# Level factors of a chunked recurrence: the lower product moved to GpSimd, score blocks of 128 rows, and another order on VectorE

## The edit

GpSimd computes the product of the lower halves (`flo = dlo * klo`), with a semaphore `l_lowk` of its own; VectorE keeps the upper one. Within a turn VectorE's order was differences, put, split, products; it becomes split, put, differences, product. The matmuls of a level take the whole chunk of 128 tokens as weights (16 of 64 moving columns instead of 32 of 32), the last level and the diagonal are computed in the same full form, and the puts cover 128 partitions instead of twice 64. The results of all levels alternate no longer between two PSUM banks; each level fills banks 0 and 1, half by half.

```diff
@@ def pe_level(pe, lev):
             if lev < LEVELS:
-                pe.wait_ge(l_fac, 2 * lev + 2)
+                pe.wait_ge(l_fac, lev + 1)
+                pe.wait_ge(l_lowk, lev + 1)
             for cc in range(TB):
                 for hd in range(HH):
-                    at, u = cc * P, HH * cc + hd
-                    if lev < LEVELS - 1:
-                        if u == 0 and lev >= 2:
-                            pe.wait_ge(l_put, 2 * (lev - 1))
-                        for b in range(2):
-                            f = qk[:, lev % 2, hd, at + HB * b:at + HB * (b + 1)]
-                            upper = f.rearrange("p (b two n) -> p b two n", two=2, n=1 << lev)[:, :, 1, :]
-                            mm = nc.tensor.matmul(aux[HB * b:HB * (b + 1), lev % 2, u * HB // 2:(u + 1) * HB // 2], f,
-                                                  upper, start=True, stop=True)
...
+                    if lev < LEVELS:
+                        f = qk[:, lev % 2, hd, cc * P:(cc + 1) * P]
+                        upper = f.rearrange("p (b two n) -> p b two n", two=2, n=1 << lev)[:, :, 1, :]
+                        if cc % 2 == 0 and hd == 0 and lev:
+                            pe.wait_ge(l_put, 2 * lev - 1 + cc // 2)
+                        mm = nc.tensor.matmul(aux[:, cc // 2, (cc % 2) * 256 + hd * 64:(cc % 2) * 256 + hd * 64 + 64],
+                                              f, upper, start=True, stop=True)
                         if cc % 2 and hd == HH - 1:
                             mm.then_inc(l_mm, 1)
                     else:
...
-                        for b in range(2):
-                            half = slice(at + HB * b, at + HB * (b + 1))
-                            mm = nc.tensor.matmul(aux[HB * b:HB * (b + 1), cc // 2, u % 8 * HB:(u % 8 + 1) * HB],
-                                                  mk[:, hd, half], mq[:, hd, half], start=True, stop=True)
-                            if cc % 2 and hd == HH - 1:
-                                mm.then_inc(l_mm, 1)
+                        if cc < 2 and hd == 0:
+                            pe.wait_ge(l_put, 2 * LEVELS - 1 + cc)
+                        at = slice(cc * P, (cc + 1) * P)
+                        mm = nc.tensor.matmul(aux[:, cc, hd * P:(hd + 1) * P], mk[:, hd, at], mq[:, hd, at],
+                                              start=True, stop=True)
+                        if hd == HH - 1:
+                            mm.then_inc(l_mm, 1)
@@ def dve_put(dve, lev):
-            if lev < LEVELS - 1:
-                n = 1 << lev
-                dve.wait_ge(l_mm, 2 * lev + 2)
-                ge(dve, l_put, 2 * lev)
-                for b in range(2):
-                    part = slice(HB * b, HB * (b + 1))
...
+            if lev < LEVELS:
+                nb, n = P >> (lev + 1), 1 << lev
                 for half in range(2):
                     dve.wait_ge(l_mm, 2 * lev + half + 1)
...
+                    nc.vector.copy_predicated(dst, mask, data).then_inc(l_put, 1)
             else:
...
+                for cc in range(TB):
+                    dve.wait_ge(l_mm, 2 * LEVELS + cc + 1)
+                    nc.vector.copy_predicated(score[:, cc], idmask[:].unsqueeze(1).to_broadcast([P, HH, P]),
+                                              aux[:, cc].rearrange("p (h t) -> p h t", h=HH)).then_inc(l_put, 1)
@@ def dve_level(dve, lev):
             if lev >= 1:
-                dve.wait_ge(l_fac, 2 * lev)
+                dve.wait_ge(l_lowk, lev)
+                dve.wait_ge(l_fac, lev)
@@ def dve_level_mul(dve, lev):
             dve.wait_ge(l_exp, lev + 1)
-            if lev == 0:
-                dve.wait_ge(m_k, HH)
...
             nc.vector.tensor_tensor(fup, dup, qup, ALU.mult).then_inc(l_fac, 1)
-            nc.vector.tensor_tensor(flo, dlo, klo, ALU.mult).then_inc(l_fac, 1)
+
+        def pool_level_mul(pool, lev):
+            pool.wait_ge(l_exp, lev + 1)
+            if lev == 0:
+                pool.wait_ge(m_k, HH)
+            if lev >= 2:
+                pool.wait_ge(l_mm, 2 * (lev - 1))
+            dlo, _ = halves(md[:], lev)
+            flo, _ = halves(qk[:, lev % 2], lev)
+            klo, _ = halves(mk[:], lev)
+            nc.gpsimd.tensor_tensor(flo, dlo, klo, ALU.mult).then_inc(l_lowk, 1)
@@ def dve_mix(dve, chain):
             for i in range(24):
                 st, g = Nth(S_MIX + i), Nth(G_MIX + i)
-                if 6 <= i < 13:
-                    dve_level(dve, i - 6)
-                if 8 <= i <= 14:
-                    dve_put(dve, i - 8)
                 split_lo(dve, st.plus(3))
...
+                if 8 <= i <= 14:
+                    dve_put(dve, i - 8)
                 if 6 <= i < 13:
+                    dve_level(dve, i - 6)
                     if i == 6:
                         gq = Nth(G_MIX + 7)
                         dve.wait_ge(proj_read[gq.slot], gq.turn + 1)
                     dve_level_mul(dve, i - 6)
@@ def pool_mix(pool):
+            for lev in range(LEVELS):
+                pool_level_mul(pool, lev)
+
             for n in range(2):
                 pool.wait_ge(v_norm, 16)
```

More of the change, by code:

```diff
@@ L293, in hybrid_blocks @@
             sem(n) for n in ("m_sig", "m_f", "m_k", "m_lf", "m_b", "m_fresh", "m_zero"))
-        l_diff, l_exp, l_fac, l_mm, l_put = (
-            sem(n) for n in ("l_diff", "l_exp", "l_fac", "l_mm", "l_put"))
+        l_diff, l_exp, l_lowk, l_fac, l_mm, l_put = (
+            sem(n) for n in ("l_diff", "l_exp", "l_lowk", "l_fac", "l_mm", "l_put"))
         i_diff, i_expd, i_expb, i_ke, i_qe, i_tr, i_ket, i_kv, i_state, i_o, i_copy, i_osq, i_ms, i_std, i_on = (
@@ L687, in dve_only_splits @@
                 split_lo(dve, Nth(s0 + n + 3))
-        HB = P // 2
         MIX_ORDER = [0, 1, 4, 5, 2, 3, 6, 7]
@@ L715, in pe_level @@
             if lev < LEVELS:
-                pe.wait_ge(l_fac, 2 * lev + 2)
+                pe.wait_ge(l_fac, lev + 1)
+                pe.wait_ge(l_lowk, lev + 1)
             for cc in range(TB):
                 for hd in range(HH):
-                    at, u = cc * P, HH * cc + hd
-                    if lev < LEVELS - 1:
-                        if u == 0 and lev >= 2:
-                            pe.wait_ge(l_put, 2 * (lev - 1))
-                        for b in range(2):
-                            f = qk[:, lev % 2, hd, at + HB * b:at + HB * (b + 1)]
-                            upper = f.rearrange("p (b two n) -> p b two n", two=2, n=1 << lev)[:, :, 1, :]
-                            mm = nc.tensor.matmul(aux[HB * b:HB * (b + 1), lev % 2, u * HB // 2:(u + 1) * HB // 2], f,
-                                                  upper, start=True, stop=True)
-                            if u == TB * HH - 1:
-                                mm.then_inc(l_mm, 1)
[L730 to L735, removed]
+                    if lev < LEVELS:
[5 more added lines that the diff above has]
+                                              f, upper, start=True, stop=True)
                         if cc % 2 and hd == HH - 1:
@@ L738, in pe_level @@
                     else:
-                        if cc % 2 == 0 and hd == 0:
-                            pe.wait_ge(l_put, 2 * LEVELS - 1 + cc // 2)
-                        for b in range(2):
-                            half = slice(at + HB * b, at + HB * (b + 1))
-                            mm = nc.tensor.matmul(aux[HB * b:HB * (b + 1), cc // 2, u % 8 * HB:(u % 8 + 1) * HB],
-                                                  mk[:, hd, half], mq[:, hd, half], start=True, stop=True)
-                            if cc % 2 and hd == HH - 1:
-                                mm.then_inc(l_mm, 1)
+                        if cc < 2 and hd == 0:
[5 more added lines that the diff above has]
+                            mm.then_inc(l_mm, 1)
         def dve_put(dve, lev):
@@ L767, in dve_put @@
                 for half in range(2):
                     dve.wait_ge(l_mm, 2 * lev + half + 1)
-                    nc.vector.tensor_copy(score[0:HB, 2 * half:2 * half + 2, :, HB:P].rearrange(
-                        "p c h t -> p (c h) t"), aux[0:HB, half].rearrange("p (c t) -> p c t", t=HB)).then_inc(l_put, 1)
-            else:
[L772 to L779, removed]
+                    dst = score[:, 2 * half:2 * half + 2].rearrange("p c h (b two n) -> p (c h) b two n", two=2,
+                                                                    n=n)[:, :, :, 1, :]
@@ new lines, in dve_put @@
+                    mask = levmask[:, lev].rearrange("p (b n) -> p b n", n=n).unsqueeze(1).to_broadcast(
+                        [P, 2 * HH, nb, n])
+                    data = aux[:, half].rearrange("p (c b n) -> p c b n", b=nb, n=n)
+                    nc.vector.copy_predicated(dst, mask, data).then_inc(l_put, 1)
+            else:
+                for cc in range(TB):
+                    dve.wait_ge(l_mm, 2 * LEVELS + cc + 1)
```

(15 more changed lines are left out.)

## The program it belongs to

```python
log_f = jnp.log(lb + (1.0 - lb) * jax.nn.sigmoid(fz))
k = (1.0 - lb) * jax.nn.sigmoid(-fz)
...
def step(S, inp):
    qc, kc, vc, lfc = inp
    b = jnp.cumsum(lfc, axis=2)
    diff = b[:, :, :, None, :] - b[:, :, None, :, :]
    decay = jnp.where(causal, jnp.exp(jnp.where(causal, diff, 0.0)), 0.0)
    scores = jnp.einsum('bhtd,bhsd,bhtsd->bhts', qc, kc, decay)
    o = (jnp.einsum('bhts,bhsv->bhtv', scores, vc)
         + jnp.einsum('bhtd,bhdv->bhtv', qc * jnp.exp(b), S))
...
```

## Baseline

| | |
|---|---|
| median of 3 runs | 1776.79 us (1773.5 to 1777.44) |
| profiled execution: its time, its span | 1776.79 us, 1775.2 us |
| PE busy | 1729.3 us, 97% |
| DVE busy | 964.0 us, 54% |
| ACT busy | 678.1 us, 38% |
| POOL busy | 167.3 us, 9% |
| chain that ended last | PE 89%, DVE 7%, ACT 2%, issue 1% |

### One profiled run, no edit

One profiled execution on the slowest core, in us unless ns is written; L12 is line 12 of the kernel. 1 busy time (PEld: TensorE's weight loads), 2 busy tenths in 40 slices (PEclk: granted clock), 3 DMA queues, 4 the chain that ended last, 5 costly groups with the idle time before them and its releaser, 6 DMA issues.

```text
span 1775.2 us, 22509 instructions
## 1 busy us (share of the span) xinstructions
PE 1729.3 (97%) x8312; PEld 1396.7 (79%) x8312; DVE 964.0 (54%) x1244; ACT 678.1 (38%) x945; POOL 167.3 (9%) x163
## 2 busy tenths in 40 slices
PE   8999999989999999999999999998999999999999
PEld 6888888857787778886888888865777777788887
DVE  4333339876964654546333333336968768744442
ACT  4232232244435455535322322235454544733321
POOL 0000001121013501012000000003010120000000
PEclk9999999999999999999999999998999999999999
DMA  5222247623222334122322323321222222133231
GB/s 207 95 95 95 95 139 244 210 70 126 73 72 75 104 131 154 60 83 72 106 95 99 101 95 107 107 83 54 84 94 92 88 86 83 59 127 111 100 104 69
DMA packets 50460, 183.74 MB, mean 104 GB/s; under 512 B 5664, under 2 KB 5920, under 8 KB 50016
## 3 DMA queue, kind: packets, MB, share of 16 engines
q1 hardware_dynamic: 44352, 161.50, 27.2%
q10 hardware_dynamic: 5040, 16.00, 2.6%
q0 software_dynamic: 1008, 5.41, 0.9%
HBM read 180.79 MB, written 2.10 MB: 103 GB/s over the span
## 4 chain that ended last, share of the span: by engine, by line
PE 89%; DVE 7%; ACT 2%; issue 1%; DMA 0%; DVEq 0%; ACTq 0%
PE proj L362 80%; PE aux L465 3%; DVE w_lo L354 1%; PE aux L1333 1%; DVE y L1487 1%; DVE a_lo L504 1%; PE aux L1320 1%; DVE h L500 1%; PE aux L1125 1%; ACT w_hi L347 1%; PE proj L1146 1%; PE aux L1310 0%; DVE score L764 0%; PE aux L1313 0%; DVE md L790 0%
## 5 line engine op out<-in xcount | busy, mean ns | idle before, releaser
L354 DVE TENSOR_TENSOR w_lo<-raw,w_hi 128x1024 fp32r<-128x1024 f32 x304 | 390.6, 1286 | 443.4 <-ACT w_hi L347 436.3
L362 PE MATMUL proj<-a_hi,w_hi 128*128 128x512 f32 x1504 | 598.3, 398 | 20.0 <-DVE a_lo L504 10.4
L362 PE MATMUL proj<-a_lo,w_hi 128*128 128x512 f32 x1504 | 589.1, 392 | 0.0
L362 PE MATMUL proj<-a_hi,w_lo 128*128 128x512 f32 x1504 | 589.1, 392 | 0.0
L347 ACT ACTIVATE w_hi<-raw 128x1024 fp32r<-128x1024 f32 x304 | 319.6, 1053 | 266.9 <-PE proj L362 243.3
L362 PEld LDWEIGHTS proj<-a_hi,w_hi 128*128 128x128 f32 x1504 | 284.5, 189 | 87.0 <-issue 26.2
L362 PEld LDWEIGHTS proj<-a_lo,w_hi 128*128 128x128 f32 x1504 | 284.6, 189 | 60.4 <-issue 2.6
L362 PEld LDWEIGHTS proj<-a_hi,w_lo 128*128 128x128 f32 x1504 | 284.3, 189 | 59.8
L362 PE MATMUL proj<-hid_hi,w_lo 128*128 128x512 f32 x352 | 137.1, 390 | 0.0
L362 PE MATMUL proj<-hid_lo,w_hi 128*128 128x512 f32 x352 | 137.1, 389 | 0.0
L362 PE MATMUL proj<-hid_hi,w_hi 128*128 128x512 f32 x352 | 137.1, 389 | 0.0
(11 more groups left out here) (296 smaller groups left out, 1941.3 us busy)
## 6 DMA issues: line engine op xcount, KB each, us to landing
raw<-stream SPq DMA_DIRECT2D x304, 512.0 KB, 3.5
ctxk<-ada_in ACTq DMA_DIRECT2D x12, 512.0 KB, 3.6
ctxv<-ada_in ACTq DMA_DIRECT2D x12, 512.0 KB, 4.2
h<-x_in SPq DMA_DIRECT2D x4, 512.0 KB, 6.9
out<-h ACTq DMA_DIRECT2D x8, 256.0 KB, 2.0
btab<-rpb_in POOLq DMA_DIRECT2D x4, 384.0 KB, 3.5
cond_row<-cond_in ACTq DMA_DIRECT2D x1, 1024.0 KB, 7.5
side<-mem_in POOLq DMA_DIRECT2D x1, 1024.0 KB, 5.1
```

The costliest lines, as they stand in the source:

```text
L354: nc.vector.tensor_tensor(w_lo[:, st.slot], raw[:, st.slot], w_hi[:, st.slot].bitcast(F32), ALU.subtract).then_inc(lo_ready, 1)
L362: mm = nc.tensor.matmul(dst, a, b, start=start and n == 0, stop=stop and n == 2)
```

## Timing with the edit

New time over old: 1.0082, so slower.

The changed kernel takes 1790.14 us (median of 4, 1789.77 to 1790.41), the one before 1776.62 us: 13.5 us more, a ratio of 1.0082 (95% interval 1.0069 to 1.0094). The ratios in this document are estimated from all fast runs on record, for this pair more than the four behind each median, so they are not exactly the quotient of the medians (here 1.0076). The span of the profiled execution went from 1775.2 to 1788.3 us, by 13.1 us.

A forecast was written before the change was run, and what follows sets the result against it. TensorE ends the kernel, but the VectorE and ScalarE loop sets the level stage. Loop delay 3.8, diagonal 1.5 and last put 0.5 make 5.8 us, plus a little for weight loads: 1776.8 + 6 = 1783 us, range 1777 to 1789.

The forecast's parts named there:

- The loop on VectorE and ScalarE sets strip 12: Seven levels: strip 12 waits for the first mv copy after level 5's exp; start moves from 471.0 to near 474.9 us.
- The new order exposes the exp, 2 us per turn: VectorE's turn: put and split ahead of the differences leave VectorE waiting out the exp; 8.2 us instead of 7.4.
- GpSimd's product runs under VectorE's product, split and put, and doesn't lengthen the turn: Level loop: GpSimd's product of about 3.1 us fits under 3.8 us of VectorE work, adding nothing to the turn.
- GpSimd's product is slow by itself, at twice 1.53 us: Level loop: GpSimd's product estimated at about 3.1 us, from 1.53 us for 512 columns.
- If GpSimd's product took 4.6 us or more, it would lengthen every turn and give some 1788 us: Level loop: alternative with a slower GpSimd product, every turn longer, some 1788 us; no separate chance given.
- A level of 16 wide matmuls costs the same 2 us as 32 narrow ones: TensorE's levels: 16 matmuls of 64 columns instead of 32 of 32 should cost about the same 2 us.
- The diagonal costs 1.5 us more: TensorE's diagonal level: computing all 128 columns takes 32 records of 0.11 us, 3.5 us instead of 2.0.
- The wide form matters only behind strip 12: TensorE's stage: the sum charged the wide form 1.5 us at the diagonal and a little for weight loads, no pace limit.

## Afterwards

### Why the prediction was too low

Forecast were 1783 us, 6 us more than before, with a range of 1777 to 1789. The direction was right, but the change costs 13.5 us, about twice as much, and 1790.14 us lie above the range.

The main cause: in the stage of the seven levels VectorE's loop takes 10.0 to 11.5 us per level instead of 7.4 to 8.7. TensorE cannot start strip 12 of the weights before ScalarE has done the sixth exp of that loop and then the first copy of `mv`, so strip 12 starts 11.4 us later (482.41 against 471.04 us). Of the 2.57 us that a later turn grew, the wait for the exp is 1.97, the held split 2.19, and the product taken away and shorter puts and differences give back 1.59. From strip 12 on the wide matmuls of two levels and of the diagonal take 5.1 us more, and 1.65 us come back because strip 12 finds the clock at its upper level.

Behind this stands a second limit that the first one covers. Without the wide matmuls and puts, but with GpSimd's product and the new order, the kernel took 1791.63 us; with the wide matmuls and puts alone it took 1786.50 us. Each of the two is enough by itself for most of the loss.

- **The loop on VectorE and ScalarE sets strip 12 (right).** TensorE waits there for the first `mv` copy before and after (2.0 and 1.5 us), and it is late by the turns of VectorE. This holds only as long as VectorE's turn is the longer one: in the kernels with the wide matmuls in which it fell below TensorE's 9.06 us for a strip and a level, TensorE set the start of strip 12 itself, at 477.1 to 479.8 us. In the full change TensorE also waits ahead of levels 2 to 4 for VectorE's put (0.7 to 1.2 us each), since every level now writes the same two banks; these waits lie ahead of the one for `mv` and lengthen nothing.
- **The new order exposes the exp, 2 us per turn (right).** VectorE idles 1.98 us in each turn. With the former order put back the turn was 8.12 us and the time 1784.8 us.
- **GpSimd's product runs under VectorE's product, split and put, and doesn't lengthen the turn (wrong, the step that failed).** The estimate of 3.1 us was near the 3.41 us of the row by luck: those contain 1.2 us of waiting for VectorE's product, and the work itself takes 2.2 us. Both engines can't do such an instruction at once. Whichever comes second is held whole: GpSimd behind VectorE's product, then VectorE's split behind GpSimd (3.39 instead of 1.23 us). With the product back on VectorE and the rest of the change kept, the split took 1.22 us and a turn 8.94 us, although VectorE did more work. With GpSimd writing zeros, about as long (2.97 us) but reading nothing, the split took 1.23 us. And with the product on GpSimd as the only change the kernel took 1780.67 us against 1775.25 us. So moving a product of 1.15 us there costs VectorE 2.2 us. The forecast had 8.2 us for a later turn and 3.8 us for the delay of strip 12; measured were 10.0 us and 11.4 us. This is what the Trainium skill states in SBUF — State Buffer, "Who interferes with whom": a VectorE instruction with two SBUF inputs contends with a GpSimd instruction that reads SBUF, and not with one that only writes. The trace agrees on both halves, with 3.39 us beside the reading product and 1.23 us beside the writes.
- **GpSimd's product is slow by itself, at twice 1.53 us (wrong size, and the clue was in that figure).** The 1.53 us were the mean of four GpSimd products of 512 columns in the kernel before. Three of them took 1.27 to 1.29 us; the fourth took 2.28 us, and it started while VectorE's split was under way and ended 1.15 us behind it. That was the same hold, averaged away:

```profile
561.28 1.47 DVE L354 TENSOR_TENSOR w_lo<-raw,w_hi 128x1024 fp32r<-128x1024 f32 x1 [4.71 <-ACT w_hi L347]
...
561.62 2.28 POOL L1077 TENSOR_TENSOR mb<-mb,mk 128x512 f32<-128x512 f32 x1
```

- **If GpSimd's product took 4.6 us or more, it would lengthen every turn and give some 1788 us (named as the other outcome).** The time came near this, but not by that road: the product took 3.4 us and lengthened the turn because VectorE was held meanwhile.
- **A level of 16 wide matmuls costs the same 2 us as 32 narrow ones (wrong).** It takes 3.52 us, 110 ns for each of 32 records. The sum had "a little" for the wider weights; at levels 5 and 6 they cost 1.5 and 1.7 us. The time follows the columns of weights, not the moving columns: the wide diagonal moves 128 columns per matmul where a wide level moves 64, and takes 112 ns per record (3.57 us in the kernel with the wide form alone). The prediction had taken 111 ns per record from matmuls with 128 columns of both kinds, and put it down to the moving ones. The Trainium skill has this in TensorE: Matmul & The Clock Gate, "LDWEIGHTS (loading the stationary operand)": loading takes the number of weight columns over 1.2, in ns. By that rule 128 columns take 107 ns, an estimate, and the 110 ns from one record to the next in the trace agree, but only at the upper clock level: level 0 of the kernel with both products on VectorE took 221 ns per record (7.06 us for 32), at a granted clock of 0.63.
- **The diagonal costs 1.5 us more (right for a wrong reason).** It took 1.8 us more, 1.6 us of it its weights (3.57 instead of 2.01 us with the wide form alone) and some 0.3 us a wait for the last put, for which up to 0.5 us were forecast; levels 5 and 6, with half the moving columns, grew by 1.5 and 1.7 us just as well.
- **The wide form matters only behind strip 12 (wrong, by silence).** With the wide matmuls and puts as the only change the kernel took 1786.50 us, 11 us more, since strip and level take TensorE 9.06 us, above VectorE's turn of 7.4 to 8.7. In the full change this is covered ahead of strip 12, as VectorE's turn is longer still. The two limits don't add: the wide form alone costs 0.63%, product and order without it 0.85%, all together 0.82%.

How much of the loss belongs to which part therefore has no single answer. Taken back one at a time, the order gives 5.3 us, the product 2.4 us and the wide form nothing (medians 1784.79, 1787.76 and 1791.63 us against 1790.14 us). These differences carry 1 to 3 us of scatter, part of it from the clock in level 0, where the same 32 records took from 4.81 to 7.06 us in the profiled executions. The new order as the only change was not run, so what it costs by itself is not shown; a turn would then take some 9.2 us, an estimate from the 8.94 us of the kernel with both products on VectorE and from the 0.3 us by which the narrow puts are longer.

### What to carry to other kernels

Before an elementwise operation goes to GpSimd, look at what VectorE does in that time: where GpSimd read SBUF and VectorE took two inputs from it the durations added here (1.15 and 2.2 us became 3.4 us), and whichever came second was held until the other was done. Look at the single rows behind a mean duration before you build on it: a row that is much longer than its neighbours may hold a wait. VectorE's work that stood behind the start of a ScalarE step was hiding that step; whoever reorders a loop has to write down, for each wait, what will lie under it afterwards. And in a pipeline with two loops near the same pace (here 7.66 us on TensorE and 7.4 to 8.7 us on VectorE) a part that is harmless beside the slower loop can be the limit once that loop is mended, so each part has to be tried alone as well as taken away.

### What the runs showed of the hardware

Two matmul streams that write the two halves of the output partitions in turn go twice as fast as one. With 64 columns of weights, the former diagonal (both halves in turn, 64 moving columns) took 2.01 us for 64 records, 31 ns each; the former level 6 (one half only, also 64 moving columns) took 2.01 us for 32 records, 63 ns each. A former level below 6, both halves in turn with 32 moving columns, took the same 31 ns per record (1.99 us for 64). The chain of the kernel before, with level 5 and level 6:

```profile
478.37 1.99 PE aux L726 x64
...
486.02 2.01 PE aux L733 x32
```

The Trainium skill says in TensorEngine Tiling (Array Packing), "Key Properties", that different tiles can load weights and multiply in parallel; the 31 and 63 ns fit this, but no run here varied the tiles alone. So the narrow form gained not only by what it left out: it loaded the same number of weight columns as the wide one (64 records of 64 columns against 32 of 128) in 2.0 instead of 3.5 us.

The exclusion could be seen in the kernel before, in the normalisation ahead of the stage. GpSimd and VectorE there:

```profile
388.85 0.74 DVE L500 SCALAR_TENSOR_TENSOR h<-h,cols,work 128x512 f32<-128x512 f32 x1
389.02 1.13 POOL L520 TENSOR_SCALAR h<-h,cols 128x512 f32<-128x512 f32 x1 [0.63 <-DVE a_lo L504]
...
389.51 1.18 DVE L504 SCALAR_TENSOR_TENSOR a_lo<-h,cols,a_hi 128x512 fp32r<-128x512 f32 x1
```

The second VectorE instruction, with two inputs in SBUF, takes 1.18 us beside GpSimd's, which reads a single large input, and 0.75 us at 384.74 us where GpSimd is idle. GpSimd's own one has a median of 1.12 us and a least of 0.69 us.
